# Conv matrices expanded on the chip from rows of taps and a mask

### Which function is being tuned?

```python
u = a * jax.nn.sigmoid(gate)                       # GLU -> (B, S, C_CONV)
u = depthwise_causal_conv(u, dw_kernel, dw_bias)   # u[t] sees t-30 .. t, k is (31, C)
u = layer_norm(u, ln_g, ln_b)
u = jax.nn.swish(u)
y_conv = u @ w_out
y_pool = pooling_branch(p, pool_w, pool_scale, w_pool_out)
merged = g_conv * y_conv + g_pool * y_pool
h = h + rms_norm(merged @ w_o, mix_post_g)
v = rms_norm(h, mlp_pre_g)
v = jnp.square(jax.nn.relu(v @ w_ff1)) @ w_ff2
h = h + rms_norm(v, mlp_post_g)
```

### Which lines change?

The host no longer prepares the matrices but rows of taps (`convk`, 384 values for each partition and set, in place of 3072) and an 8-column mask in `vecs`. The rows go to one of three buffers in the space of `pmb`, whose last readers are the pooling matmuls. A tensor-tensor multiply of the rows, repeated 8 times each, by the mask, repeated 384 times, writes the set of matrices: on GpSimd for even sets, on VectorE for odd ones. Sets 11 and 12 use two more buffers in the space of the second gated-projection weight, so that from set 8 on the expansion for set `w + 5` follows the matmuls of set `w`. Four pairs of Silu operations are issued one unit earlier, and the load of `w_conv_out` waits for set 15 too.

```diff
--- before.py
+++ after.py
@@ -162,11 +162,11 @@
     w_o = din("w_o", [DM, DM])
     w_ff1 = din("w_ff1", [DM, 4096])
     w_ff2 = din("w_ff2", [4096, DM])
-    vecs = din("vecs", [128, 24])
+    vecs = din("vecs", [128, 32])
     gbd = din("gb", [5, DM])
     identd = din("ident", [128, 128])
     pmd = din("pm", [128, 4 * 304])
-    convw = din("convw", [8, 128, 16 * 3 * 128])
+    convk = din("convk", [16, 128, 8 * 3 * 16])
     out = nc.dram_tensor("out", [NT, DM], F32, kind="ExternalOutput").ap()
     hal = nc.dram_tensor("hal", [2, H, 512], BF16, kind="Internal").ap()
 
@@ -182,7 +182,8 @@
         mv = T("mv", [128, 16, 2], F32)
         rsd = T("rsd", [128, 2, 16], F32)
         epst = T("epst", [128, 2], F32)
-        vec = T("vec", [128, 24], F32)
+        vec = T("vec", [128, 32], F32)
+        cmb = T("cmb", [128, 8], BF16)
         identb = T("identb", [128, 128], BF16)
         pmb = T("pmb", [128, 4, 304], BF16)
         UH = gb[:, 0, 128:256].bitcast(BF16).rearrange("p (h m g) -> p h m g", h=2, m=2)
@@ -207,7 +208,8 @@
         pth = aview(OFF_C + 12288, 1024)
         xs = aview(OFF_C, 6 * 2048).bitcast(F32).rearrange("p (b n) -> p b n", b=6)
         UTt = [aview(OFF_C + b * 2304, 2304, g=16, m=144) for b in range(2)]
-        Wc = [aview(OFF_C + 4608 + b * 3072, 3072, g=8, d=3, n=128) for b in range(3)]
+        WC_OFF = [OFF_C + 4608, OFF_C + 7680, OFF_C + 10752, OFF_S + 8192, OFF_S + 11264]
+        Wc = [aview(o, 3072, g=8, d=3, n=128) for o in WC_OFF]
         wgc = aview(OFF_C, 8192, k=8, n=1024)
         XT_OFF = [OFF_C + 8192, OFF_C + 10240, OFF_S + 4096, OFF_S + 6144]
         xt = [aview(o, 2048).bitcast(F32) for o in XT_OFF]
@@ -257,8 +259,11 @@
             kb.reg(("UT", b), (OFF_C + b * 2304, 2304))
             kb.reg(("UTh", b), (OFF_C + b * 2304, 2304))
             kb.disjoint([("UT", b), ("UTh", b)])
+        for b in range(5):
+            kb.reg(("Wc", b), (WC_OFF[b], 3072))
+        kb.reg("pmb", (ARENA_N + 8192, 1216))
         for b in range(3):
-            kb.reg(("Wc", b), (OFF_C + 4608 + b * 3072, 3072))
+            kb.reg(("kch", b), (ARENA_N + 8192 + 384 * b, 384))
         kb.reg("wgc", (OFF_C, 8192))
         for b in range(4):
             kb.reg(("xt", b), (XT_OFF[b], 2048))
@@ -637,9 +642,21 @@
         fold_ev = []
 
 
+        def wc_buf(w):
+            return {11: 3, 12: 4, 13: 2, 14: 0, 15: 1}.get(w, w % 3)
+
+        kch = [pmb[:].rearrange("p g n -> p (g n)")[:, i * 384:(i + 1) * 384] for i in range(3)]
+
+        def wk_load(w):
+            wload(kch[w % 3], convk[w], [("kch", w % 3)])
+
         def wc_load(w):
-            kb.op("pool", lambda e: e.dma_start(out=Wc[w % 3].rearrange("p g d n -> p (g d n)"), in_=convw[w // 2][:, (w % 2) * 3072:(w % 2 + 1) * 3072],
-                                                max_dma_last_dim=1024), writes=[("Wc", w % 3)], dma=True)
+            b = wc_buf(w)
+            src = kch[w % 3].rearrange("p (x o) -> p x o", o=1).to_broadcast([128, 384, 8])
+            msk = cmb[:].rearrange("p (o c) -> p o c", o=1).to_broadcast([128, 384, 8])
+            TTOP("dve" if w % 2 else "pool", Wc[b].rearrange("p g d (r c) -> p (g d r) c", c=8), src, msk, ALU.mult, [("kch", w % 3), "cmb"], [("Wc", b)])
+            if w + 3 < 16:
+                wk_load(w + 3)
 
         def cv_t2(cc):
             bf, h = cc % 2, cc // 4
@@ -650,18 +667,20 @@
         def cv_mm(cc, q):
             bf = cc % 2
             w = cc * 2 + q // 2
+            wb = wc_buf(w)
             b = nb()
             for g4 in range(4):
                 gl = q * 4 + g4
                 for d in range(3):
-                    MM(ps[:, b, g4 * 128:(g4 + 1) * 128], UTt[bf][:, gl, 14 + d:142 + d], Wc[w % 3][:, gl % 8, d, :], d == 0, d == 2,
-                       [("UT", bf), ("UTh", bf), ("Wc", w % 3)], [PSK(b)])
+                    MM(ps[:, b, g4 * 128:(g4 + 1) * 128], UTt[bf][:, gl, 14 + d:142 + d], Wc[wb][:, gl % 8, d, :], d == 0, d == 2,
+                       [("UT", bf), ("UTh", bf), ("Wc", wb)], [PSK(b)])
             dst = ru[:, cc, :].rearrange("p (r g c) -> p g r c", r=16, g=16)[:, q * 4:q * 4 + 4, :, :]
             bia = gb[:, 1, cc * 128 + q * 32:cc * 128 + q * 32 + 32].rearrange("p (g o c) -> p g o c", g=4, o=1).to_broadcast([128, 4, 16, 8])
             TTOP("dve", dst, ps[:, b, :].rearrange("p (g r c) -> p g r c", g=4, r=16), bia, ALU.add,
                  [PSK(b), ("gb", 1)], [("cv", cc, q)])
-            if q % 2 == 1 and w + 3 < 16:
-                wc_load(w + 3)
+            nw = w + (3 if w < 8 else 5)
+            if q % 2 == 1 and nw < 16:
+                wc_load(nw)
 
         def ln_stat(h, r):
             kb.op("dve", lambda e: e.bn_stats(out=bst[:, r, 6 * h:6 * h + 6], in_=ru[:, 4 * h:4 * h + 4, r * 128:(r + 1) * 128]),
@@ -741,12 +760,16 @@
 
 
         DMA("sp", gb[:, 1, :], gbd[4:5, :].partition_broadcast(128), [], [("gb", 1)])
-        for w in range(3):
-            wc_load(w)
+        COPY("dve", cmb[:], vec[:, 24:32], ["vec"], ["cmb"])
         for r in range(16):
             glu(0, r)
             if r in (0, 1):
                 some_pools(4)
+            if r == 1:
+                for w in range(3):
+                    wk_load(w)
+                for w in range(3):
+                    wc_load(w)
             if r == 2:
                 glu_halo(0)
             if r == 6:
@@ -792,8 +815,10 @@
             side1.insert(2 * n + 3, lambda r=r: ln_stat(0, r))
         side1.pop(0)()
         side1.pop(0)()
+        wc_load(11)
+        wc_load(12)
         interleave(groups[:12], side1, 3)
-        wload(S[1][:, :, :], wco_v, ["wco"], after=[kb.last_write[("Wc", 0)]])
+        wload(S[1][:, :, :], wco_v, ["wco"], after=[kb.last_write[("Wc", 1)]])
         wload(wgc, w_in_v[:, :, 3072:4096], ["wgc"])
 
         def ln_a(rs):
@@ -823,8 +848,8 @@
         t3_pair(1)
         for n in range(20, 32):
             groups[n]()
-            if n in (23, 26, 29, 31):
-                i = (n - 22) // 3
+            if n in (22, 25, 28, 30):
+                i = (n - 21) // 3
                 silu_pair(i)
                 if i < 2:
                     t3_pair(i + 2)
@@ -1015,24 +1040,23 @@
         pm[0:32, g, 288:304] = prev[96:128, :]
     return pm.reshape(128, 4 * 304)
 
-def _conv_mats(dw_kernel):
-    k = np.asarray(dw_kernel, np.float32)
-    W = np.zeros((8, 16, 8, 16, 3, 16, 8), np.float32)
-    kk = k.reshape(31, 8, 16, 8)
+def _conv_rows(dw_kernel):
+    k = np.asarray(dw_kernel, np.float32).reshape(31, 8, 2, 8, 8)
+    K = np.zeros((8, 2, 16, 8, 8, 3, 16), np.float32)
     for d in range(3):
         for r in range(16):
             for rp in range(16):
                 j = 16 * (d - 2) + r - rp + 30
                 if 0 <= j <= 30:
-                    for c in range(8):
-                        W[:, r, c, :, d, rp, c] = kk[j, :, :, c]
-    return W.reshape(8, 128, 16 * 3 * 128)
+                    K[:, :, r, :, :, d, rp] = k[j].transpose(0, 1, 3, 2)
+    return K.reshape(16, 128, 8 * 3 * 16)
 
 def _prep_inputs(inp):
     f = lambda a: np.ascontiguousarray(np.asarray(a, dtype=np.float32))
     x = f(inp["x"])
     cm = lambda v: f(v).reshape(8, 128).T
-    vecs = np.zeros((128, 24), np.float32)
+    vecs = np.zeros((128, 32), np.float32)
+    vecs[:, 24:32] = np.tile(np.eye(8, dtype=np.float32), (16, 1))
     vecs[:, 0:8] = cm(inp["conv_ln_g"])
     vecs[:, 8:16] = cm(inp["conv_ln_b"])
     vecs[:, 16:24] = cm(inp["pool_scale"])
@@ -1042,7 +1066,7 @@
     shared["vecs"] = vecs
     shared["gb"] = gbm
     shared["ident"] = np.eye(128, dtype=np.float32)
-    shared["convw"] = _conv_mats(inp["dw_kernel"])
+    shared["convk"] = _conv_rows(inp["dw_kernel"])
     maps = []
     for c in range(NCORES):
         b, half = divmod(c, 2)
```

### What does the profiler show before the change?

One profiled execution on the slowest core, in us unless ns is written; L12 is line 12 of the kernel. 1 busy time (PEld: TensorE's weight loads), 2 busy tenths in 40 slices (PEclk: granted clock), 3 DMA queues, 4 the chain that ended last, 5 costly groups with the idle time before them and its releaser, 6 DMA issues.

```text
span 971.6 us, 14273 instructions; the slowest of 8 cores (962.5 to 971.6 us)
## 1 busy us (share of the span) xinstructions
PE 947.4 (98%) x4990; PEld 479.7 (49%) x4990; DVE 405.3 (42%) x651; ACT 326.8 (34%) x592; POOL 42.4 (4%) x50
## 2 busy tenths in 40 slices
PE   5999999999989999999999999999999999999997
PEld 3555666775544444444444444444444444444444
DVE  3364232332647415675665541344323442333222
ACT  3565322111102492565544341133312341223211
POOL 3001000010110000010101000000000000000000
PEclk9999999999989999999999999999999999999999
DMA  9999602999999759569879994310242014210021
GB/s 193 217 218 177 77 1 46 138 155 144 126 121 177 131 123 148 112 143 234 152 195 177 201 177 109 98 65 1 66 127 93 19 26 116 96 47 1 1 87 66
DMA packets 125144, 111.69 MB, mean 115 GB/s; under 512 B 56945, under 2 KB 107377, under 8 KB 125074
## 3 DMA queue, kind: packets, MB, share of 16 engines
q0 software_dynamic: 55136, 46.45, 35.3%
q1 hardware_dynamic: 69792, 64.05, 25.7%
q10 hardware_dynamic: 146, 0.27, 0.1%
HBM read 127.78 MB, written 16.84 MB: 149 GB/s over the span
## 4 chain that ended last, share of the span: by engine, by line
PE 94%; DMA 4%; ACT 1%; issue 1%; DVE 0%; POOL 0%; DVEq 0%; ACTq 0%; POOLq 0%
PE ps L342 93%; DMA arena<-w_in 2%; DMA arena<-convw 2%; ACT arena L355 1%; PE ps L345 1%; ACT L355 0%; DVE arena L375 0%; POOL arena L378 0%; DVE arena L365 0%; DVEq L173 0%; ACT tmpA L355 0%; ACT junkb L355 0%; ACTq L140 0%; DVEq L140 0%; DVE sm L369 0%
## 5 line engine op out<-in xcount | busy, mean ns | idle before, releaser
L342 PE MATMUL ps<-arena 128*128 128x512 bf16 (+2 forms) x4560 | 916.8, 364 | 9.6 <-DMA arena<-convw 4.2
L342 PEld LDWEIGHTS ps<-arena 128*128 128x128 bf16 x4560 | 454.7, 104 | 464.3 <-issue 15.4
L355 ACT ACTIVATE tmpA<-ps 128x512 f32<-128x512 f32 x226 | 133.7, 595 | 343.2 <-PE ps L342 331.3
L358 DVE TENSOR_TENSOR arena<-tmpA 128x512 bf16<-128x512 f32 x128 | 88.2, 692 | 112.1 <-ACT tmpA L355 112.1
L358 DVE TENSOR_TENSOR arena<-ps,tmpA 128x512 bf16<-128x512 f32 x64 | 44.0, 691 | 151.8 <-ACT tmpA L355 133.5
L355 ACT ACTIVATE junkb<-ps 128x512 bf16<-128x512 f32 (+1 forms) x65 | 38.4, 591 | 177.5 <-DVE tmpA L358 112.7
L358 DVE TENSOR_TENSOR tmpA<-ps,gbt 128x512 f32<-128x512 f32 (+1 forms) x65 | 44.3, 681 | 34.3 <-PE ps L342 28.9
L355 ACT ACTIVATE junkb<-arena 128x1024 bf16<-128x1024 f32 (+1 forms) x33 | 34.6, 1050 | 60.6 <-DMA arena<-out 50.6
L358 DVE TENSOR_TENSOR sm<-sm 128x1 f32<-128x1 f32 x33 | 5.3, 160 | 108.5 <-ACT junkb L355 108.5
L355 ACT ACT_TABLE_LOAD x35 | 44.9, 1283 | 10.9 <-DVE mv L671 3.1
L355 ACT ACTIVATE arena<-ps 128x512 bf16<-128x512 f32 (+1 forms) x58 | 33.2, 586 | 36.2 <-PE ps L342 34.0
(11 more groups left out here) (40 smaller groups left out, 143.2 us busy)
## 6 DMA issues: line engine op xcount, KB each, us to landing
arena<-xh SPq DMA_DIRECT2D x32, 512.0 KB, 8.7
arena<-w_ff POOLq DMA_DIRECT2D x16, 1024.0 KB, 25.0
out<-arena SPq DMA_DIRECT2D x31, 512.0 KB, 3.0
arena<-out SPq DMA_DIRECT2D x28, 512.0 KB, 3.8
arena<-convw POOLq DMA_DIRECT2D x16, 768.0 KB, 13.0
arena<-w_in POOLq DMA_DIRECT2D x4, 1024.0 KB, 67.0
arena<-w_in POOLq DMA_DIRECT2D x2, 2048.0 KB, 22.6
arena<-w_in POOLq DMA_DIRECT2D x4, 512.0 KB, 20.3
```

The source lines that it names most:

```text
L342: kb.op("pe", lambda e: e.matmul(out_ap, lhsT=lhsT, rhs=rhs, start=start, stop=stop, skip_group_check=skip), reads=reads, writes=writes)
L355: kb.op("act", lambda e: e.activation(out=out_ap, in_=in_ap, func=func, **kw), reads=reads, writes=writes)
L358: kb.op(eng, lambda e: e.tensor_tensor(out=out_ap, in0=in0, in1=in1, op=op), reads=reads, writes=writes)
```

### How fast was the old version?

| what | value |
|---|---|
| time, median of 3 runs (range) | 973.26 us (968.52 to 973.6) |
| the profiled execution's time | 973.2 us |
| its span, slowest core (7) | 971.6 us |
| its shortest span (core 1) | 962.5 us |
| TensorE matmuls busy | 947.4 us, 98% of the span |
| VectorE busy | 405.3 us |
| ScalarE busy | 326.8 us |
| GpSimd busy | 42.4 us |
| HBM read by the core | 127.78 MB |
| 16 loads of conv matrices, median from issue to landing | 13.0 us |

### What was expected?

TensorE was taken to bound the kernel, 947.4 us busy in 971.6 us of span. 971.6 - 7.4 - 1.0 + 0.5 = 963.7 us of span, plus 1.6 us between span and time, gave 965.3 us, range 961 to 970 us.

### What happened to the run time?

The edit saved 0.76% of the run time.

The change takes 964.42 us (median of 6 runs, 963.99 to 966.31) against 973.17 us before (6 runs, 968.52 to 974.85): ratio 0.9924, 95% interval 0.9907 to 0.9941. The medians lie 8.8 us apart; the ratio stands for 7.4 us, because it weighs all runs and two of the six before took only 968.52 and 969.94 us. The profiled execution took 966.31 us. Its slowest core spans 964.7 us; before, the slowest spanned 971.6 us. The fastest core moved by 2.2 us (962.5 before, 960.3 after): the cores spread over 9.1 us before and over 4.4 us now.

What follows compares the result with a forecast made beforehand.

Steps and rivals of the forecast that it cites:

- one late transfer of a conv matrix: Core 7, the slowest: TensorE waits 4.2 us for it, plus about 3.2 us of lowered clock; the change removes it.
- 7.4 of the 9.1 us: Share of the span difference between cores 7 and 1 (971.6 against 962.5 us) explained by one wait and what follows.
- Five buffers as a help: Second half of the conv matrices: five buffers give more lead; no separate size given.
- The clock: Core 7, 12 us around the wait: granted clock 0.73, costing about 12 x 0.27 = 3.2 us beyond the wait.
- The earlier Silu, 1.0 us: Silu starts one unit earlier, which may take back up to 1.0 us of a wait for ScalarE.
- VectorE's products: Eight products on VectorE, each bounded by 4.1 us, 33 us in all, falling beside matmuls.
- The fear for 284 to 300 us: Core 1, where VectorE is busy 14.35 of 16 us: a product there delays evictions; eight PSUM banks should absorb most.
- The allowance: 0.5 us added to the span for evictions delayed by VectorE's products.
- The slower ending that was named: Second conv stage: evictions slip past the PSUM banks, two or three 4 us stalls, about 980 us; slower overall 0.07.
- GpSimd has nothing else to compute: GpSimd is free for its products, which have two matrices' time to finish; no cost was given.

### Why was the prediction right?

**The main cause.** It was forecast that the change would remove one late transfer of a conv matrix on the slowest core and the fallen clock behind it, 4.2 + 3.2 = 7.4 us, and that the slowest core would come near the others; 965.3 us was given, and 964.42 us measured. This held. From the halo's transpose at the head of the second conv stage to the last statistics of the layer norm, the slowest core took 79.6 us before, and every core takes 72.5 us with the change: 7.1 us, of which 4.2 us were the wait and the rest the lower clock. Another 1.3 us came off behind it on every core (663.8 to 662.5 us), so that the slowest core of before would have come to 971.6 - 7.1 - 1.3 = 963.2 us, where the forecast's span was 963.7 us. The slowest core after is another one, at 964.7 us, because it reached the stage last (229.7 us). What carries the gain is that the matrices are no longer loaded whole, 22 MB less that each core reads from HBM, and not the buffers. With whole matrices from DRAM the kernel took 971.4 us with three buffers and 971.2 us with five; expanded on the chip, 965.7 us with three and 964.4 us with five. So the expansion is worth 5.8 us with three buffers and 6.8 us with five, and the two further buffers 0.2 and 1.2 us, neither clear of noise; beside expansion the stretch took 72.5 us on every core with three buffers too.

**Where the reading was too narrow.** The prediction took 7.4 of the 9.1 us between the slowest core and the fastest for this one wait. The slowest had been 3.0 us behind before the stage began (228.3 against 225.3 us), and lost 6.1 us more in the stage, because the fastest lost 1.0 us there itself. Nor would the wait of that core alone have brought the time down to 965 us: another core waited 4.0 us for matrices (span 968.4 us), and five waited 0.8 to 2.4 us for a transposed chunk of the convolution's input (two of them spanned 967.3 us). The forecast came out because the change removes these waits as well, which the prediction did not look at; that part is luck. The sum also starts from one execution, and the six before the change took 968.5 to 974.9 us; that the profiled one, at 973.2 us, lay near their median is luck too.

**Five buffers as a help: wrong.** The prediction named the longer lead as part of what removes the wait. With whole matrices and five buffers the wait for matrices did vanish and was replaced at once: a transpose of the next chunk of the input came late, TensorE waited 5.1 us for it, and the granted clock over 12 us was 0.73 again. A set of matrices landed in 13.8 to 20.4 us in place of 10.5 to 12.5 us, the transposes in 14.4 to 15.5 us in place of 11.8 to 14.6 us; with the change they take 4.2 to 4.3 us. Here a load asked for earlier took its place in the transfer engines from others. Whether it is bytes or descriptors that fill them was not separated: the bytes and the packets of a core both fell with the change.

**The clock: right in kind, a little too high.** The prediction priced the lower clock at 12 x 0.27 = 3.2 us, over a window that holds the wait too. The stretches of that core, one by one (stretch, its length, busy, granted clock):

```profile
core 7: us, PE busy (x), PEclk, DMA share, GB/s
276.00:278.00 2.00, 0.00 (x0) 0.87 1.46 196
278.00:280.00 2.00, 1.33 (x13) 0.50 1.15 157
...
284.00:286.00 2.00, 2.00 (x16) 0.92 0.02 3
```

The clock fell to the lower of its two levels, 1.2 GHz in place of 2.4, while TensorE still waited, and there it costs nothing; the 5.7 us of work done at half clock cost 2.8 us. With all products on GpSimd the stall is longer, 5.4 us, and the work at half clock 4.1 us, which costs 2.1 us. So counting only the wait would have missed about 40% of the loss in one case and over a quarter in the other. It is not so for every wait: another core waited 4.0 us in two parts of 2.4 and 1.5 us before the change, and its clock stayed at 1.00 throughout.

**The earlier Silu, 1.0 us: right.** TensorE's wait for it fell from 1.4 us to 0.5 us on the slowest core. Alone it moved the time by nothing that could be measured (ratio 0.9994, 0.9982 to 1.0007), but an interval that wide holds a gain of 1 us, and the trace has it: the part from the last statistics to the end fell from 663.8 to 662.7 us on all eight cores. With the change it is 662.5 us.

**VectorE's products.** The bound was 4.1 us for each and 33 us for eight; seven took 3.35 us and one 7.72 us, 31.2 us in all. The fear for 284 to 300 us was misplaced, since the last product runs at 260 us. The allowance was 0.5 us: in the profile of the change TensorE waits for an eviction by VectorE only once, 0.2 to 0.6 us on five cores and not at all on three, and that wait comes right behind the first product, the one that was held to over 7 us.

**The slower ending that was named.** It was VectorE's products, held up by GpSimd's, that would let evictions slip past the PSUM banks. The mechanism exists, but from the engine that the prediction had called free: "GpSimd has nothing else to compute" counted only whether its products would be in time. With all sixteen on GpSimd they were in time and the kernel still took 973.3 us, because three of them end to end held one small copy on VectorE for 11.54 us. The change escapes since it alternates the engines: two products of GpSimd never stand end to end in its conv stages, and no copy there is held for longer than about one product (4.5 us at most). That eight banks cover such a hold is read from TensorE, which waits for no eviction in these stages.

### What carries over to other kernels?

Where a transfer is late and the transfer engines are full, look at the landing times of every queue that shares them: here a deeper prefetch moved the wait to another transfer, and loading less removed it. Data with known zeros or repeats can be written on the chip by an idle engine at a price of a few microseconds per set. When GpSimd gets such work, keep its operations short and apart, because a small copy within SBUF in VectorE's queue, and every eviction behind it, waited for their end. And read the slowest core beside the others: several had waits of the same kind, and their marks in the trace (when a stage begins, how long it takes) tell a late start from a loss within it.

### What did the runs show of the hardware?

GpSimd and VectorE hold each other up in some operations and not in others. Timeline of the change, core 0, GpSimd:

```profile
109.98 5.30 POOL L363 TENSOR_TENSOR arena<-pmb,cmb 128x3072 bf16<-128x3072 bf16 x1 [1.97 <-ACT tmpA L360]
...
230.98 5.32 POOL L363 TENSOR_TENSOR arena<-pmb,cmb 128x3072 bf16<-128x3072 bf16 x1
...
250.05 5.52 POOL L363 TENSOR_TENSOR arena<-pmb,cmb 128x3072 bf16<-128x3072 bf16 x1 [2.81 <-PE ps L347]
```

VectorE in the same run:

```profile
110.77 7.72 DVE L363 TENSOR_TENSOR arena<-pmb,cmb 128x3072 bf16<-128x3072 bf16 x1 [3.34 <-DMA pmb<-convk]
...
231.91 4.52 DVE L380 COPY arena<-gbt 128x32 bf16<-128x32 bf16 x2
...
247.06 3.35 DVE L363 TENSOR_TENSOR arena<-pmb,cmb 128x3072 bf16<-128x3072 bf16 x1
...
250.93 0.68 DVE L686 BATCH_NORM_STATS2 bst<-arena 128x6 f32<-128x512 bf16 x1
...
255.46 0.17 DVE L380 COPY arena<-gbt 128x32 bf16<-128x32 bf16 x1
```

A product on VectorE takes 3.35 us by itself. The one that began 0.8 us after GpSimd's took 7.72 us: GpSimd's was over at 115.28 us, and 115.28 + 3.35 = 118.6 us is about where it ended, 118.5 us. Two small copies at 231.91 us took 4.52 us together, ending with GpSimd's product, while the statistics at 250.93 us took their usual 0.68 us beside one. In the other order it is GpSimd that waits: its product at 250.05 us, begun while VectorE's ran until 250.41 us, took 5.52 us in place of 5.32. The Trainium skill, SBUF — State Buffer, section "Who interferes with whom", says that VectorE and GpSimd share one pair of ports, that copies and two-input operations in SBUF can need it, and that the one that issues second blocks for the whole of the other's instruction. This trace agrees for one product (7.72 us against 3.35); in the run with all products on GpSimd the hold lasted 11.54 us, over the rest of one GpSimd instruction and two more, which is longer than one instruction. There the measurement decides: operations of GpSimd without a gap between them held VectorE's copy throughout.
